# Projecting two of four q/k/v slabs before the attention, and spreading the other two through it matmul by matmul

### What does this kernel compute?

```python
h = rmsnorm(x, g_pre_mix)
proj = einsum('bsd,de->bse', h, w_in)          # [u_pool | q | k | v], 512 columns each
y_pool = multiscale_pool(u_pool, ...) @ w_br_pool
# stick-breaking attention, 8 heads of 64, strictly causal:
z = q @ k.T * 64**-0.5
log_1mb = where(mask, log_sigmoid(-z), 0)
tail = cumsum(log_1mb, axis=3, reverse=True) - log_1mb
attn = where(mask, exp(log_sigmoid(z) + tail), 0)
o_sb = attn @ v
...                                            # gates, w_out, residual, squared-ReLU MLP of 4096
```

### Which lines change?

The q, k, v groups of slabs 0 and 1 are both computed before the attention, evicted by ScalarE as slab 0 was. Slabs 2 and 3 stay deferred, in bank 7 and evicted by VectorE, but as a list of single operations (8 matmuls and an eviction per group, 108 per slab): slab 2 is spread over the 48 tiles of query slabs 0 and 1, slab 3 over the 48 tiles of query slab 2. That is 2 or 3 operations behind each tile, and a group over 4 tiles.

```diff
-        def proj_fm(c, cc, s, b, ev):
+        def proj_fm(c, cc, s, b, ev, lazy=False):
             wv = wslot_view(sl[c])
+            ops = []
             for k in range(8):
-                mm(bank(b), wv[:, k, cc * 128:(cc + 1) * 128], hT_span(k, s), k == 0, k == 7,
-                   [r_ws[sl[c]]] + r_hT[4 * s:4 * s + 4], [rbank[b]])
+                ops.append((lambda k=k: mm(bank(b), wv[:, k, cc * 128:(cc + 1) * 128], hT_span(k, s), k == 0, k == 7,
+                                           [r_ws[sl[c]]] + r_hT[4 * s:4 * s + 4], [rbank[b]])))
...
+            ops.append(evac)
+            if lazy:
+                return ops
+            for o in ops:
+                o()
...
-        for c in (1, 2):
-            for cc in range(4):
-                proj_fm(c, cc, 0, nextbank(), "act")
-        for tt in range(4):
-            proj_v(tt, nextbank(), "act")
+        NPRE = 2
+        for s in range(NPRE):
+            for c in (1, 2):
+                for cc in range(4):
+                    proj_fm(c, cc, s, nextbank(), "act")
+            for tt in range(4 * s, 4 * s + 4):
+                proj_v(tt, nextbank(), "act")
         deferred = {}
-        for s in range(1, 4):
-            deferred[s] = [("fm", 1, cc, s) for cc in range(4)] + [("fm", 2, cc, s) for cc in range(4)] + \
-                          [("v", tt) for tt in range(4 * s, 4 * s + 4)]
+        for s in range(NPRE, 4):
+            micro = []
+            for c in (1, 2):
+                for cc in range(4):
+                    micro += proj_fm(c, cc, s, 7, "dve", lazy=True)
+            for tt in range(4 * s, 4 * s + 4):
+                micro += proj_v(tt, 7, "dve", lazy=True)
+            deferred[s] = micro
...
-        for j in range(3):
-            idx = [n for n, t in enumerate(tiles) if t["j"] == j]
-            gl = deferred[j + 1]
-            for g, grp in enumerate(gl):
-                n = idx[min(len(idx) - 1, (g * len(idx)) // len(gl))]
-                sched.setdefault(n, []).append(grp)
+        for s_ in range(NPRE, 4):
+            lo = 0 if s_ == NPRE else min(n for n, t in enumerate(tiles) if t["j"] == s_ - 1)
+            hi = min(n for n, t in enumerate(tiles) if t["j"] == s_)
+            micro = deferred[s_]
+            for g, op_ in enumerate(micro):
+                n = lo + (g * (hi - lo)) // len(micro)
+                sched.setdefault(n, []).append(op_)
...
-            for grp in sched.get(n, []):
-                if grp[0] == "fm":
-                    proj_fm(grp[1], grp[2], grp[3], 7, "dve")
-                else:
-                    proj_v(grp[1], 7, "dve")
+            for op_ in sched.get(n, []):
+                op_()
```

More of the change, by code:

```diff
@@ L361, in proj_fm, with evac, proj_v @@
                 dst, rd, sc = KT[:, cc, s * 512:(s + 1) * 512], r_KT[cc][s], 1.0
[L362 to L366, removed]
-            else:
-                P.add("dve", lambda e: e.tensor_copy(dst, bank(b)), [rbank[b]], [rd])
-        def proj_v(tt, b, ev):
+            def evac():
+                if ev == "act":
+                    act(dst, bank(b), AF.Copy, [rbank[b]], [rd], scale=sc)
+                elif sc != 1.0:
+                    P.add("dve", lambda e: e.tensor_scalar(out=dst, in0=bank(b), scalar1=sc, scalar2=None, op0=ALU.mult),
+                          [rbank[b]], [rd])
+                else:
+                    P.add("dve", lambda e: e.tensor_copy(dst, bank(b)), [rbank[b]], [rd])
+            ops.append(evac)
[3 more added lines that the diff above has]
+                o()
+        def proj_v(tt, b, ev, lazy=False):
             wv = wslot_view(sl[3])
+            ops = []
             for k in range(8):
-                mm(bank(b), hT_tile(k, tt), wv[:, k, :], k == 0, k == 7, [r_ws[sl[3]], r_hT[tt]], [rbank[b]])
+                ops.append((lambda k=k: mm(bank(b), hT_tile(k, tt), wv[:, k, :], k == 0, k == 7,
+                                           [r_ws[sl[3]], r_hT[tt]], [rbank[b]])))
             dst = VV[:, tt, :]
[L375 to L378, removed]
+            def evac():
+                if ev == "act":
+                    act(dst, bank(b), AF.Copy, [rbank[b]], [r_V[tt]])
+                else:
+                    P.add("dve", lambda e: e.tensor_copy(dst, bank(b)), [rbank[b]], [r_V[tt]])
+            ops.append(evac)
+            if lazy:
+                return ops
+            for o in ops:
+                o()
         for s in range(4):
```

### What does the profiler show before the change?

How to read it: one execution, slowest core, us unless ns; L and a number is a source line. 1 busy time by engine, 2 the same in 40 slices (tenths; PEclk the granted TensorE clock), 3 DMA queues, 4 the chain that set the end, 5 groups by cost and what they waited for, 6 DMA issues and landing times.

```text
span 1351.8 us, 16673 instructions; the slowest of 8 cores (1334.8 to 1351.8 us)
## 1 busy us (share of the span) xinstructions
PE 1119.9 (83%) x5264; PEld 466.2 (34%) x5264; DVE 691.5 (51%) x816; ACT 676.2 (50%) x1023; POOL 81.6 (6%) x111
## 2 busy tenths in 40 slices
PE   2697987777777667669979979799999969999993
PEld 1342322222222212224424434444444424444441
DVE  3456767677777787773423449634301064340106
ACT  4346778788888999982212248633301023330102
POOL 0100000000100000000010010010100101101000
PEclk9998989888888988899989989899999979999997
DMA  9800000000700002011060092445454564644503
GB/s 256 168 6 0 1 1 1 1 1 0 94 1 1 1 0 32 1 36 59 0 94 1 0 184 66 79 73 84 64 92 63 77 172 63 91 66 75 81 1 125
DMA packets 55142, 74.79 MB, mean 55 GB/s; under 512 B 3216, under 2 KB 48400, under 8 KB 55056
## 3 DMA queue, kind: packets, MB, share of 16 engines
q0 software_dynamic: 46992, 46.27, 23.8%
q1 hardware_dynamic: 8064, 27.44, 5.9%
HBM read 111.59 MB, written 8.39 MB: 89 GB/s over the span
## 4 chain that ended last, share of the span: by engine, by line
PE 61%; issue 13%; ACT 12%; DVE 7%; DMA 5%; SPq 2%; POOL 0%; DVEq 0%; ACTq 0%; POOLq 0%
PE pp L195 57%; ACT RX L203 10%; DVE RX L396 4%; PE pp L193 3%; DMA WS<-w_in 2%; SPq L184 2%; DMA RX<-x 1%; DMA WS<-w_br_sb 1%; DMA WS<-w_out 1%; DVE pp L849 1%; DVE R L849 1%; ACT ST L203 1%; PE pp L312 1%; DVE R L423 1%; POOL WS L188 0%
## 5 line engine op out<-in xcount | busy, mean ns | idle before, releaser
L195 PE MATMUL pp<-R,WS 128*128 128x512 bf16 x1920 | 437.6, 387 | 19.7 <-DVE ST L396 10.3
L195 PE MATMUL pp<-WS,R 128*128 128x512 bf16 x1408 | 312.5, 382 | 10.2 <-DMA WS<-w_out 7.2
L396 DVE TENSOR_TENSOR RX<-pp,RX 128x1024 f32<-128x1024 f32 (+3 forms) x236 | 217.5, 925 | 162.5 <-PE pp L195 101.7
L195 PEld LDWEIGHTS pp<-R,WS 128*128 128x128 bf16 x1920 | 188.6, 100 | 256.1 <-issue 44.0
L203 ACT ACTIVATE RX<-pp 128x1024 f32<-128x1024 f32 (+3 forms) x176 | 151.4, 867 | 94.7 <-PE pp L195 62.7
L195 PEld LDWEIGHTS pp<-WS,R 128*128 128x128 bf16 x1408 | 136.7, 98 | 177.1 <-issue 19.3
L203 ACT ACTIVATE RX<-RX,ST 128x1024 bf16<-128x1024 f32 (+3 forms) x160 | 161.9, 1012 | 0.2
L396 DVE TENSOR_TENSOR R<-pp,GB 128x512 bf16<-128x512 f32 x128 | 88.4, 691 | 135.2 <-ACT GB L203 135.2
L203 ACT ACTIVATE GB<-pp 128x512 f32<-128x512 f32 x128 | 76.3, 597 | 146.2 <-PE pp L195 142.0
L203 ACT ACTIVATE RX<-RX 128x1024 bf16<-128x1024 f32 (+3 forms) x160 | 147.6, 922 | 1.3 <-DVE RX L396 1.3
L193 PE MATMUL pp<-RX,CBF 128*128 128x512 bf16 (+3 forms) x320 | 95.6, 384 | 42.9 <-ACT RX L203 42.8
(11 more groups left out here) (67 smaller groups left out, 574.2 us busy)
## 6 DMA issues: line engine op xcount, KB each, us to landing
WS<-w_up POOLq DMA_DIRECT2D x32, 512.0 KB, 7.6
WS<-w_down POOLq DMA_DIRECT2D x32, 512.0 KB, 6.3
RX<-x SPq DMA_DIRECT2D x26, 512.0 KB, 18.8
out<-RX SPq DMA_DIRECT2D x16, 512.0 KB, 2.9
WS<-w_in POOLq DMA_DIRECT2D x8, 512.0 KB, 18.0
WS<-w_gate POOLq DMA_DIRECT2D x8, 512.0 KB, 10.5
R<-x SPq DMA_DIRECT2D x6, 512.0 KB, 8.1
GB<-gains SPq DMA_DIRECT2D x4, 512.0 KB, 8.0
```

Of the source, the lines that this page charges most:

```text
L195: P.add("pe", lambda e: e.matmul(out, lhsT, rhs, start=start, stop=stop), reads, writes)
L396: P.add("dve", lambda e: e.tensor_tensor(out=out, in0=a, in1=b_, op=op), reads, writes)
```

### What were the times without the change?

| | before |
|---|---|
| median of 3 runs | 1355.49 us (1354.22 to 1477.49) |
| profiled execution, its time | 1353.3 us |
| its span, slowest core (all cores) | 1351.8 us (1334.8 to 1351.8) |
| PE busy | 1119.9 us (83%) |
| VectorE (DVE) busy | 691.5 us (51%) |
| ScalarE (ACT) busy | 676.2 us (50%) |
| DMA | 74.79 MB, mean 55 GB/s |

### What did the forecast say?

ScalarE was taken as the attention's nearest limit. The terms -23 (groups) + 17 (later start) + 8 (spread matmuls) - 2 (start) summed to 0, so 1354 us, between 1339 and 1368 us; within 2% 0.84.

### Did it help?

The kernel now needs 2.2% less time.

The kernel after takes 1325.73 us (median of 8 runs, 1324.32 to 1326.86) against 1356.62 us before in the same series: a ratio of 0.9783, 95% interval 0.9771 to 0.9795, some 29 us faster. Medians are over all runs; ratios and intervals leave out disturbed runs, in which the cores of a die ran at a lower clock than usual. The profiled spans of the cores lie between 1314.1 and 1323.1 us (before 1334.8 to 1351.8).

The account below looks back on a forecast made before the run.

Parts of the forecast that it names:

- 23 us less for the groups: In the attention: all 36 deferred groups, some 64 us of matmuls, visibly cost about 23 us, which the change takes away.
- the spread matmuls: In the attention: the 192 matmuls that stay are 43 us of work; if a fifth shows, they cost 8 us.
- a livelier start: A start on a TensorE that did not idle may give 2 us back.
- later start: Before the attention: slab 1's 96 matmuls, then 16 pooling evictions, bring the first exp at about 136 us, 17 us later.
- the strongest counter-case: In the attention: matmuls hide fully, diagonal tiles tighten; gain up to 45 us against 17, 1327 us; over 2% faster 0.08.
- the measure of a chain without groups: From query slab 3: diagonal tiles 11.2 us a chain, full tiles 2.91; slab 1 without groups 91.4 us, slab 2 137.9.

### Why the prediction failed

**The outcome and its main cause.** The attention works through one query slab of 512 tokens after the other; a slab has four chains, one for each pair of heads, and a chain four diagonal tiles and, from slab 1 on, full tiles behind them. The kernel became 29 us faster (ratio 0.9783) where no change was forecast. The main cause is the fine grain of the deferred projections: with whole groups put back, and all else left as in the kernel after, it took 1355.02 us, the time of the kernel before (ratio 1.000). That gain has two parts. A group of 8 matmuls in a row holds back the next scores: ScalarE, which limits the attention, waited 19.1 us for line 195, which issues the scores, in query slab 2 before and 2.6 us after. And 2 or 3 matmuls behind every tile keep TensorE's granted clock at 1.00 in query slabs 1 and 2, where on the slowest core it was 0.93 and 0.89. Whole groups with unread filler matmuls between them ran at 1.00 in these two slabs and took 1341.72 us, so about 13 of the 29 us come with the clock and about 16 with the place of the groups. On top stands a side effect of 8 us in the MLP, which the early slab's costs eat up.

**The sum, term by term.** Forecast were 23 us less for the groups, 8 more for the spread matmuls and 2 less for a livelier start, so 17 us less for the attention; it took some 35 us less (7, 12 and 16 in slabs 0, 1 and 2). Against that stood 17 us of later start, and 16.5 were measured. The MLP stood at nothing, and behind the attention the kernel became 10.6 us shorter. The 2 us for the start were not measured by themselves.

**Right: the later start.** It was forecast that the early slab costs 17 us, since 96 more matmuls and then 16 pooling evictions come ahead of the first exp. It came at 135.6 us instead of 119.1: 16.5 us.

**Right in number, by luck: the strongest counter-case.** It was said that spread matmuls might hide fully and the diagonal tiles tighten, for 1327 us; 1325.73 us was measured. But the 45 us it set for the attention's gain were 35 in the trace; the rest came from the MLP. Nor was it the diagonal tiles: in query slab 2 the eight full tiles of a chain went from 26.9 us to between 23.4 and 24.0, the four diagonal ones from between 10.1 and 11.3 to between 9.8 and 10.2.

**Wrong: the measure of a chain without groups.** The step that failed first: a chain of query slab 3, which carries no groups, takes 46.1 us; twelve full tiles at 2.91 us were taken off, and the 11.2 us left were held to be the four diagonal tiles, "set by latency", and to be what the other slabs could reach. But a full tile did not always take 2.91 us there. One chain of that slab before, by the first exps of its first diagonal tile, its first full tile and the next chain:

```profile
459.70 0.37 ACT L203 ACTIVATE RX<-pp 128x256 f32<-128x256 f32 x1
...
470.09 1.01 ACT L203 ACTIVATE RX<-pp 128x1024 f32<-128x1024 f32 x1
...
506.21 0.38 ACT L203 ACTIVATE RX<-pp 128x256 f32<-128x256 f32 x1 [0.36 <-PE pp L195]
```

That is 10.4 us for the diagonal tiles and 36.1 for the full ones, at a granted clock of 0.89 to 0.90 in this slab. With two filler matmuls behind each of its tiles the clock went to 1.00 and its middle chains took 44.8 us, which leaves 9.9 us beside 12 x 2.91. By that measure slabs 1 and 2 would take an estimated 86 and 132.7 us without groups: the groups cost 13 and 17 us there, not the 8 and 12 forecast, and this holds the slow clock that went with them. The stage without groups had a slow clock in it, and its cost, some 1.3 us a chain, was read as latency. The Trainium skill, "TensorE: Matmul & The Clock Gate", section "What's actually happening", says that the clock depends on how busy TensorE has recently been and that throttled is its default; the step from 0.89 to 1.00 by added work agrees with it.

**Wrong: the price of the spread matmuls.** Forecast were 8 us, a fifth of 43 us of matmuls. Chains of slabs 1 and 2 with them take 21.8 and 33.6 us, against 21.5 and 33.2 by 2.91 us a full tile and 9.9 us for the diagonal: 0.3 to 0.5 us a chain, some 3 us over these two slabs; slab 0 was not told apart. Nearly all of the work fits into time in which TensorE would wait.

**Missing: the banks of the MLP.** The prediction held everything behind the attention fixed. It got 10.6 us shorter. The early groups draw banks from the running counter, and so the MLP's second half begins with the bank that is emptied first instead of the fifth: TensorE's wait of 8.67 us became less than 2 us at a time, and no slow matmuls follow it (8 took 3.57 us behind the long wait, 1.89 later). Putting the old phase back cost the new kernel 8 us (1334.66 us); giving the old kernel the new phase, with nothing else changed, saved 6.5 us by the ratio (0.9952). The other 2 us are within what the cores differ by: in the mean of all eight the stretch became 7.7 us shorter.

**What the early slab itself is worth.** The kernel with the early slab but whole groups equals the kernel before, bank gain included, so by subtraction the early slab alone loses about 8 us: some 16 us of later start against what the attention gives back. One reason is the clock. With 8 of 12 groups gone from it, query slab 0 took 52.7 us on the slowest core as before, at a clock of 0.85 instead of 0.96. Yet with a single bank the fine grain did not work without the early slab. With slabs 1, 2 and 3 all spread matmul by matmul and no early slab the kernel took 1364.01 us, slower than before: groups then ended within a tile's share, and the next one waited up to 2.8 us for the single bank's eviction, 33.2 us in query slabs 0 and 1 together. The Trainium skill, "Perfetto Trace Analysis", section "Matmuls", advises rotating independent matmul groups through different banks so that one's eviction overlaps the next one's matmuls; this wait, behind the eviction of a single bank, agrees with it. The kernel after gets by with one bank because its groups take four tiles exactly. Whether a second bank would save the fine grain without the early slab wasn't tried.

### What carries over to other kernels?

Where a foreign group of matmuls stands in the queue of an engine that feeds the limiting one, spread it in pieces no longer than the gaps, and let each piece's eviction fall well ahead of the next use of its bank. Before taking a stage as the measure of "without this cost", look at its granted clock: here the stage without that cost ran at 0.89 to 0.90 and held a cost of its own. And where buffers are given out by a running counter, adding or moving work shifts the phase of all later stages: compare the waits behind the change, too.

### What was unexpected of the hardware?

More matmuls made a stage faster: 128 unread matmuls in query slab 3 raised the granted clock from 0.89 to 1.00 and shortened it from 181.1 to 177.0 us, with ScalarE as busy as before (168.4 and 168.6 us). And one program in one execution ran query slab 1 in 95.1 us on a core at a clock of 1.00 and in 110.1 us on another at 0.81.
